# Low part of an expert's weights: one subtraction of 2048 columns in place of two of 1024

**Profile.** How to read it: one execution, slowest core, us unless ns; L and a number is a source line. 1 busy time by engine, 2 the same in 40 slices (tenths; PEclk the granted TensorE clock), 3 DMA queues, 4 the chain that set the end, 5 groups by cost and what they waited for, 6 DMA issues and landing times.

```text
span 3150.9 us, 53066 instructions
## 1 busy us (share of the span) xinstructions
PE 3071.4 (97%) x20576; PEld 2829.0 (90%) x20576; DVE 2028.1 (64%) x2128; ACT 1725.0 (55%) x2031; POOL 1337.6 (42%) x587
## 2 busy tenths in 40 slices
PE   8999999999899999999999999999999999999998
PEld 8998999998699989999999999997888888888887
DVE  7554645545433374375534652839899899999997
ACT  5443445433244344745444456547777777777775
POOL 6763777771057564497877754760000000000000
PEclk9999999999999999999999999999999999999999
DMA  6543554553245443345555434457998998988985
GB/s 241 185 173 128 192 182 167 186 186 137 77 174 187 160 161 141 128 174 181 184 184 186 176 133 147 148 208 287 353 369 339 366 361 331 381 345 342 377 343 218
DMA packets 97230, 704.14 MB, mean 223 GB/s; under 512 B 10929, under 2 KB 10929, under 8 KB 11601
## 3 DMA queue, kind: packets, MB, share of 16 engines
q1 hardware_dynamic: 96768, 700.13, 59.7%
q10 hardware_dynamic: 288, 2.10, 0.2%
q0 software_dynamic: 48, 0.13, 0.0%
HBM read 701.27 MB, written 1.05 MB: 223 GB/s over the span
## 4 chain that ended last, share of the span: by engine, by line
PE 82%; issue 10%; POOL 3%; DVE 3%; ACT 1%; DVEq 0%; DMA 0%; POOLq 0%; ACTq 0%
PE bank L666 24%; PE bank L667 24%; PE bank L668 24%; POOL half_lo L628 3%; PE bank L1179 2%; PE bank L1321 1%; PE bank L813 1%; DVE expert_parts L2693 1%; PE bank L1367 1%; PE bank L915 0%; PE bank L1192 0%; PE bank L1339 0%; PE bank L937 0%; PE bank L816 0%; PE bank L1218 0%
## 5 line engine op out<-in xcount | busy, mean ns | idle before, releaser
L628 POOL TENSOR_TENSOR half_lo<-ring,half_hi 128x1024 fp32r<-128x1024 f32 x582 | 1336.8, 2302 | 776.6 <-ACT half_hi L1452 775.7
L1452 ACT ACTIVATE half_hi<-ring 128x1024 fp32r<-128x1024 f32 x582 | 615.4, 1062 | 768.9 <-PE bank L668 714.6
L666 PE MATMUL bank<-h_hi,half_hi 128*128 128x256 f32 x2928 | 831.9, 284 | 15.2 <-POOL half_lo L628 15.2
L667 PE MATMUL bank<-h_lo,half_hi 128*128 128x256 f32 x2928 | 824.4, 282 | 0.0
L668 PE MATMUL bank<-h_hi,half_lo 128*128 128x256 f32 x2928 | 824.1, 281 | 0.0
L666 PEld LDWEIGHTS bank<-h_hi,half_hi 128*128 128x128 f32 x2928 | 554.1, 189 | 22.0 <-POOL half_lo L628 14.7
L667 PEld LDWEIGHTS bank<-h_lo,half_hi 128*128 128x128 f32 x2928 | 553.0, 189 | 0.7
L668 PEld LDWEIGHTS bank<-h_hi,half_lo 128*128 128x128 f32 x2928 | 552.8, 189 | 0.0
L1916 ACT ACTIVATE expert_parts<-ring 128x1024 fp32r<-128x1024 f32 x336 | 337.4, 1055 | 109.7 <-PE bank L668 109.7
L666 PE MATMUL bank<-expert_parts,h_hi 128*128 128x512 f32 x896 | 355.0, 396 | 6.8 <-DVE expert_parts L2693 5.4
L668 PE MATMUL bank<-expert_parts,h_hi 128*128 128x512 f32 x896 | 350.1, 391 | 0.0
(11 more groups left out here) (422 smaller groups left out, 5541.5 us busy)
## 6 DMA issues: line engine op xcount, KB each, us to landing
ring<-stream SPq DMA_DIRECT2D x327, 1024.0 KB, 4.8
ring<-experts SPq DMA_DIRECT2D x168, 1024.0 KB, 6.6
kept<-experts SPq DMA_DIRECT2D x112, 1024.0 KB, 7.0
lent<-experts SPq DMA_DIRECT2D x56, 1024.0 KB, 6.9
lent<-mem ACTq DMA_DIRECT2D x2, 1024.0 KB, 7.2
con<-consts SPq DMA_DIRECT2D x1, 1377.0 KB, 11.7
kept<-x_in SPq DMA_DIRECT2D x1, 1024.0 KB, 4.9
kept<-mem SPq DMA_DIRECT2D x1, 1024.0 KB, 15.7
```

Source lines behind the costliest of these rows:

```text
L628: nc.gpsimd.tensor_tensor(half_lo[h % HALVES], by_tile(ring[:, u % RING, s * HALF:(s + 1) * HALF]), half_hi[h % HALVES].bitcast(F32), ALU. ...
L666: mm(dst, w_hi, x_hi, start=start, stop=False, skip_group_check=shared)
L667: mm(dst, w_hi, x_lo, start=False, stop=False, skip_group_check=shared)
L1452: nc.scalar.activation(half_hi[h % HALVES], by_tile(ring[:, u % RING, s * HALF:(s + 1) * HALF]), ACT.Copy).then_inc(hi_ready, 1)
```

**Starting point.**

| what | us |
|---|---|
| median of 3 runs | 3151.67 (3149.93 to 3153.04) |
| the profiled execution | 3152.66 |
| its span, first to last instruction | 3150.9 |
| one expert's pass | 124.0 |
| PE busy in the whole span | 3071.4 (97%) |
| DVE busy in the whole span | 2028.1 (64%) |
| ACT busy in the whole span | 1725.0 (55%) |
| mean granted TensorE clock | 0.992 |

**Computes.**

```python
logits = (x2 @ router_w) + router_b
top_val, top_idx = lax.top_k(logits, TOP_K)           # 2 of 8 experts for each token
gates = jax.nn.softmax(top_val, axis=-1)
...
def expert_block(args):
    tok_b, e_b = args
    xb = x2[tok_b]                                     # up to 128 tokens of one expert
    return (silu(xb @ w1[e_b]) * (xb @ w3[e_b])) @ w2[e_b]
...
y = y_blk.reshape(P, D) * buf_g[:, None]
return jnp.zeros((T, D), x2.dtype).at[buf_tok].add(y)
```

**Change tried.** The two subtractions of a unit become one over all its 2048 columns. It waits for both halves of the high part (`moe_hi` at 2u+2) and raises `moe_lo` by one per unit instead of two. The waits on `moe_lo` follow: TensorE waits once for a unit, before its first half, and SyncE's counts are halved. ScalarE's copies, the loads and the matmuls are as they were.

```diff
             def expert_load(s, r, before=0):
 
-                sp.wait_ge(moe_lo, 2 * BODY * r + 2 * (before + s - BODY + 1))
+                sp.wait_ge(moe_lo, BODY * r + (before + s - BODY + 1))
                 expert_in(s, r)
...
                 def expert_half(u, s, c):
 
-                    pe.wait_ge(moe_lo, 2 * EXPERT_UNITS * n + 24 * c + (2 * u + s + 1))
+                    if s == 0:
+                        pe.wait_ge(moe_lo, EXPERT_UNITS * n + 12 * c + (u + 1))
                     return w_hi[u % RING], w_lo[u % RING]
...
             def low(u, c=0, n=0):
 
-                for s in range(2):
-                    dve.wait_ge(moe_hi, 2 * EXPERT_UNITS * n + 24 * c + (2 * u + s + 1))
-                    v.tensor_tensor(w_lo[u % RING][:, s * HALF:(s + 1) * HALF], expert_ring[u % BODY][:, s * HALF:(s + 1) * HALF],
-                                    w_hi[u % RING][:, s * HALF:(s + 1) * HALF].bitcast(F32), ALU.subtract).then_inc(moe_lo, 1)
+                dve.wait_ge(moe_hi, 2 * EXPERT_UNITS * n + 24 * c + (2 * u + 2))
+                v.tensor_tensor(w_lo[u % RING], expert_ring[u % BODY], w_hi[u % RING].bitcast(F32), ALU.subtract).then_inc(moe_lo, 1)
```

**Effect.** The edit cost 0.56% of the run time.

| | before | after |
|---|---|---|
| median of the runs (us) | 3151.42 | 3169.82 (3167.39 to 3170.61) |
| ratio to before, 95% interval | | 1.0056 (1.0044 to 1.0067) |
| span of the profiled execution | 3150.9 | 3168.8 |
| first pass | 126.87 | 130.61 |
| second to seventh pass | 124.03 | 125.91 |

A forecast was written before the change was run, and what follows sets the result against it. PE bounds the stage, with DVE close behind. Seven steady passes at 1.90 (13.3) plus 2.9 for the first give 16.2 us on 3152.66, so 3168.9, or 3167.9 for the median; forecast 3168, range 3160 to 3172, chance 0.75.

The forecast's parts named there:

- The price of the instruction: DVE's merged subtraction of 2048 columns: 2.29 us, holding DVE 2.21 in a queue against 2.27 for the two.
- The three places: Units 3, 6 and 10 of a pass, where PE would wait for the subtraction: delays of 1.02, 1.71 and 1.90 us.
- Both added waits: DVE starts after ACT's second half, about 1 us later; PE starts a unit only when its whole low part is written.
- The term of 2.9 for the first pass: First pass: 2.02 us at unit 3 plus 0.88 behind it, with bounds of 0 and 1.8 on the latter.
- the sum of 16.2 for the stage: Mixture-of-experts stage: 13.3 us for seven steady passes at 1.90 each, plus 2.9 for the first.
- the queue of DVE behind high(4): DVE's work after ACT's copies of unit 4, without idle time to unit 10: delays of 1.71 and 1.90 us.
- Faster: Rival: DVE at 92% is the limit and the stall at unit 10 goes; 5.6 us less, 3146, chance 0.06.
- No difference: Rival: only unit 3 stalls, DVE catches up by units 6 and 10; 2 us more, 3154, chance 0.07.
- A dear instruction: Rival: the merged subtraction takes 2.44 us, delaying units 3, 6 and 10 further; 7 more, 3175, chance 0.06.
- The clock: Rival: PE's clock falls after each of 24 stalls, 1.4 us lost each; 34 us more, 3202, chance 0.06.
- SP's waits for low parts: SP's load issue: it already waited for both halves; loads a microsecond later still leave over 2 us.
- PE's wait taken away: PE loses one of two waits a unit; matmuls already stand 0.227 us apart there, so nothing is won.

The follow-up runs named there:

- The two runs that split them: Kernel before with two subtractions kept: PE alone waiting for both, 3163.7 us; DVE alone waiting for both halves of ACT's copies, 3159.4 us.
- halves at unit 3: The changed kernel with unit 3 of each pass still subtracted in two halves: 3168.3 us, 1.0054 of the kernel before.
- high(3) first: The changed kernel with ACT's copies and DVE's subtraction of unit 3 moved ahead of other work at the pass start: 3163.0 us, 1.0036 of before.
- the kernels at PE's floor: Kernel before with six small gate operations moved behind unit 39's subtraction, 3146.0 us; the same with units outside 3 to 10 merged, 3148.8 us.

**Why the prediction was right.**

**The price of the instruction.** 2.29 us was taken, between bounds of 2.12 and 2.44. The durations (ns, min/median/max), which answer to the earlier trace rows:

```profile
L2693 DVE TENSOR_TENSOR expert_parts<-ring,expert_parts x112: 2274/2292/2295, 2133.3 to 3129.6; 128x2048 fp32r<-128x2048 f32 x112
```

The Trainium skill ("VectorE: DVE Perf Modes", section on the TRN2 errata) gave 2291 ns; the trace agrees. In a queue one of them holds DVE for 2.19, where 2.21 was taken.

**The three places.** All three stalls stand at units 3, 6 and 10 of every steady pass and nowhere else. The prediction had a delay of 1.02 at unit 3, 1.71 after unit 6 and 1.90 after unit 10 against before; the trace has 1.01, 1.67 and 1.88, and the steady pass grew by 1.88. In all the view has 23 waits, 16.2 us, where 24 and some 20 were named: the last pass has none at unit 3.

**Both added waits.** The prediction followed them together. The two runs that split them give 1.13 for PE's and 0.93 for DVE's, worked out before they ran as 1.14 and 0.96.

**The first pass was sized too small, the last too large.** The term of 2.9 for the first pass measured 3.74. Read at the second matmul of each unit, from the first gather, PE is 2.08 us later than before at unit 3 (2.02 was worked out), 2.73 at unit 4, 3.24 at unit 6 and 3.70 at unit 10. So units 6 and 10 added 0.97 where 0.88 was taken. The other 0.65 is the lower clock, which the prediction had only as a rival for all stalls and not in the sum of the first pass: all twelve matmuls of unit 3 ran at the lower level, 0.43 apart, and before the last of them stood 0.23 apart again. The last pass was counted as a steady one, 1.90, and grew by 1.09. ACT loads no function table there:

```profile
3026.52 2.01 ACT L1917 ACTIVATE expert_parts<-ring 128x1024 fp32r<-128x1024 f32 x2 [0.71 <-PE bank L668]
3028.43 1.24 ACT L1948 ACTIVATE hid_hi<-bank,small 128x512 fp32r<-128x512 f32 x2
3029.57 2.00 ACT L1917 ACTIVATE expert_parts<-kept 128x1024 fp32r<-128x1024 f32 x2
```

Its steady passes have a load of 1.28 us between the first two of these rows. Without it high(3) is ready in time and the pass has only two stalls. It was to be seen before: its stall at unit 10 was 0.45 and not 0.74, and its pass 123.71. The two errors, +0.84 and -0.81, cancel, so the sum of 16.2 for the stage met 16.06 with more luck than its terms deserve. The 0.7 and 1.2 us of the profiled execution outside the passes were in no term.

**What hid the loss's shape.** The prediction named the queue of DVE behind high(4) and worked the delays out as one chain, and this is what the runs confirm. It did not say what follows from that, that the stall at unit 3 is free; the runs with halves at unit 3 and with high(3) first showed it.

**The rivals.** Faster, because DVE at 92% was the limit: it fell, unit 3 stalls, and the kernels at PE's floor show that less work on DVE gains nothing. It was right in one point, that the present stall at unit 10 was DVE's queue. No difference: DVE had not caught up by unit 6. A dear instruction: 2.29. The clock: none of the stalls of 0.23 to 0.74 us idle was followed by the lower clock, only the one of 4.04 in the first pass.

**What was costed at nothing.** SP's waits for low parts grew from 785.2 to 802.3 us in all, about as much as the stage did, and no wait of the stage is for a load. PE's wait taken away gave nothing that shows: from the second to the last matmul unit 7 takes 2.26 us with two waits (2412.17 to 2414.43 before) and with one (2420.17 to 2422.43 after).

**What to carry to other kernels.**

Before two instructions are merged to save their fixed cost, look at who waits for the first of them, and who waits for the first half of its input: the merge moves the first result later by a whole half, 1.07 us here, against 0.06 saved. A margin has to be worked out for each unit in a queue without idle time and not only for the first that is short, since a stall hides the one behind it; three expectations here missed a neighbour in this way (unit 4, units 7 and 11, and unit 11 again). And where a queue of small operations stands in front of the piece that the busiest engine waits for, moving it to a place with room is worth more than making it shorter.

**What was not expected of the hardware.**

In the passes PE's granted clock fell after long idle times only. In the first pass 2.19 us idle was followed by a mean of 0.58 over 4.1 us, and 4.04 us by 0.50 over 5.3 us, while 1.47 us in front of unit 0 and 0.74 us at unit 3 of later passes were followed by matmuls at their usual distance of 0.23 us. Idle times of 2.02 to 3.31 us at unit 3 of the first pass in the other kernels were followed by the lower level too. Where between 1.47 and 2.02 us the fall begins, and whether the idle time alone decides it, the runs don't say.

ACT loads a function table twice in each pass of the loop, 1.28 us each time, and not at all in the last pass, which stands outside the loop. The first of the two stands in front of the first activation of the pass. In front of high(3) it did not share the wait of that activation: in the first pass it started at 2136.27, right behind the copy before it, and high(3) came behind it after 4.63 us idle. In front of `ye_high` it came behind the wait: in the first pass of the change it started at 2144.87, after 8.58 us idle, 0.11 after the write that `ye_high` waits for. What decides between the two, the runs don't say, so where a load lands has to be read from the trace.
